# A two-layer decoder step: normalised and mixed rows turned by DMA instead of by TensorE

## The chip, the cores and the metric

The kernel runs on one core of one Trainium2 chip, as one program with one launch. The metric is the device time of an execution in microseconds (us). Its engines are TensorE (PE in the profile), VectorE (DVE), ScalarE (ACT), GpSimd (POOL), which here loads weights, and SyncE (SP), which here issues nearly all other DMAs. Each engine works its own instructions strictly in the order of its queue and waits on semaphores.

## The reference

2048 prompt rows and 32 sample rows (8 sequences of 4) of width 1024 pass through two layers. Each layer normalises the rows, projects them, runs attention with a window of 128 on one group of columns and retention on another, gates both and adds an output projection:

```python
h = rms_norm(x, norm_g)
p = jnp.einsum('ntd,de->nte', h, w_in)
qa, ka, va, ga, qb, kb, vb, gb = jnp.split(p, offs, axis=-1)
...
attn = swa_prompt(qa, ka, va, sinks[l])
ret, S = retention_prompt(qb, kb, vb)
...
mixed = jnp.concatenate([jax.nn.silu(ga) * attn, jax.nn.silu(gb) * ret], axis=-1)
return x + jnp.einsum('nte,ed->ntd', mixed, w_out)
```

Caches, retention states and the rows after both layers are returned, all in float32.

## The kernel before

The rows are cut into 17 steps: 16 tiles of 128 prompt rows and one of the 32 sample rows. `T0`, `T1`, `S` (the sample rows) and `T2` are the first steps of the stages behind A, `F` is the last. A layer has four stages with a projection each, in this order: A (attention, 1280 columns of `w_in`), B0 and B1 (two heads of retention each, 1024 columns), O (`w_out`, 1024 columns). Every stage runs its 17 steps with all 8 blocks of 128 input channels.

Products are made in float16 with both operands split in a high and a low half; three matmuls (high x high, high x low, low x high) stand for one (`proj`, L449). The weights of a stage arrive in float32 in `w_a` or `w_b` and are split in place: ScalarE writes a chunk's high half (`w_high`, L1477), VectorE its low half (`w_low`, L847), and since the halves go over raw columns, chunk after chunk waits for the other engine. Ahead of this stand the largest magnitude of every block (`w_absmax`, L830) and a scale from them (`w_scale`), with a reduction over the partitions on GpSimd between.

The stationary operand of a matmul has channels on partitions, while rows arrive with tokens on partitions. So rows have to be turned. Before, TensorE does it: eight float32 turns of 128 x 128 into two PSUM banks (`tr8`, L648), from where ScalarE copies the high halves (`hi`, L1613) and VectorE subtracts them for the low halves (`lo`, L1164). This is done for `h`, the normalised rows, into `hT`, which holds the halves of all rows of a layer; and for `mixed`, scaled per row, into `mT`, which holds two tiles.

- **Prologue** (before layer 0's A): 17 tiles of x are loaded four at a time into `x4`; ScalarE squares a tile and sums it (L1631), VectorE makes the reciprocal root in a chain of dependent small operations (`h_rstd_pair`, L815 to L821, a pair of tiles at once), ScalarE scales the tile (L1642), TensorE turns it, ScalarE and VectorE make the halves. From the pair of tiles 6 and 7 on, one or two blocks of the weights are split after each pair. The order is written out by hand.
- **Output stage** O: per step SP loads the tile's `mixed` rows and x rows, VectorE finds the largest magnitude of each `mixed` row (L1147), ScalarE scales the rows (L1608), TensorE turns them (`o_Tm`) while it projects an earlier tile, and VectorE adds the product to x (`o_add`, L1191). SP stores the sum. In layer 0 the sum is also layer 1's input: its rows are squared, scaled, turned (`h_T`) and split here, and the weights of layer 1's A are loaded, scaled and split (`w_low` in `o_step`).

The order of TensorE's work in a step is fixed by `step2`: four half pieces of 12 matmuls (block halves of the two 512-column pieces) with a list of other work behind each.

## Time and profile before

| | us |
|---|---|
| median of 3 runs | 2054.8 (2054.79 to 2057.21) |
| the profiled execution | 2057.81 |
| its span, first to last instruction | 2055.3 |
| TensorE busy in the span | 1915.4 (93%) |
| VectorE busy | 1451.5 (71%) |
| ScalarE busy | 782.3 (38%) |
| first projection matmul (layer 0, A) | 113.26 |
| first projection matmul of layer 1's A | 1094.41 |

A window names a stretch of the span and tells how long each engine was busy in it. The view in order of time gives for each instruction its start and duration, and in brackets how long its engine was idle before it and what ended that. Matmuls are pipelined, so the start of one group to the start of the next is the better measure of a group than its own duration. The mean granted clock of TensorE over the execution is 0.976 of its full 2.4 GHz.

### The profile page before, as it was taken

The page shows a single profiled execution, that of the slowest core. Times are in us where ns is not written, and L with a number is a line of the kernel's source. Part 1 is how long each engine was busy: PE and PEld are TensorE (multiplying, and loading weights), DVE is VectorE, ACT ScalarE, POOL GpSimd, SP SyncE. Part 2 cuts the span into 40 slices and gives each one's busy share as a digit, 9 for nine tenths or more (in the row PEclk, how much of TensorE's full clock was granted, in tenths as well). Part 3 has the DMA queues.
Part 4 walks back from the last instruction along what each step waited for, and adds up shares of the span by engine and source line. Part 5 has one row for each costly group of instructions (what it writes and reads, how often), then busy time and mean ns, then how long its engine had stood idle before and what let it go on. Part 6 is the DMA issues. An engine that isn't in the chain of part 4 may idle for free.

```text
span 2055.3 us, 38859 instructions
## 1 busy us (share of the span) xinstructions
PE 1915.4 (93%) x12808; PEld 1111.9 (54%) x12808; DVE 1451.5 (71%) x5064; ACT 782.3 (38%) x1977; POOL 67.7 (3%) x108
## 2 busy tenths in 40 slices
PE   2279999999999999999998999999999999999999
PEld 2246565555555555554554655565555555555454
DVE  6548999987665676668874799999766567666342
ACT  5634555552222223234653445555322221223121
POOL 4000000010000000030001000000000000000000
PEclk9589999999999999999999999999999999999999
DMA  8631000021100210053333000001210021002442
GB/s 277 235 106 28 16 16 10 15 74 60 31 10 10 96 60 10 13 190 115 131 124 123 28 15 11 15 13 34 80 50 10 13 96 60 10 10 91 144 153 92
DMA packets 68283, 137.52 MB, mean 67 GB/s; under 512 B 9808, under 2 KB 40720, under 8 KB 67888
## 3 DMA queue, kind: packets, MB, share of 16 engines
q1 hardware_dynamic: 58464, 100.76, 14.3%
q0 software_dynamic: 9728, 35.66, 5.1%
q8 instruction: 43, 0.70, 0.1%
q14 instruction: 48, 0.39, 0.1%
HBM read 97.27 MB, written 49.68 MB: 71 GB/s over the span
## 4 chain that ended last, share of the span: by engine, by line
PE 40%; DVE 12%; issue 2%; ACT 2%; DMA 1%; DVEq 0%; SPq 0%; ACTq 0%
PE PA L461 16%; PE PB L461 15%; DVE r L997 2%; DVE r L973 1%; DVE mix L1037 1%; DVE w_mx L830 1%; PE OB L626 1%; PE S L607 1%; PE TK L596 1%; ACT r L1541 1%; PE S L642 1%; PE X L648 1%; PE OB L633 1%; PE X L559 1%; PE TK L648 1%
## 5 line engine op out<-in xcount | busy, mean ns | idle before, releaser
L461 PE MATMUL PA<-w_a,hT 128*128 128x512 f16 (+1 forms) x1920 | 403.1, 360 | 8.1 <-DVE land L951 8.1
L461 PE MATMUL PB<-w_a,hT 128*128 128x512 f16 (+1 forms) x1920 | 402.1, 359 | 0.0
L461 PEld LDWEIGHTS PA<-w_a,hT 128*128 (+1 forms) x1920 | 185.3, 99 | 181.3 <-DVE land L951 9.0
L461 PEld LDWEIGHTS PB<-w_a,hT 128*128 (+1 forms) x1920 | 184.6, 98 | 178.1 <-issue 10.5
L1541 ACT ACTIVATE r<-r,nm,unqk 128x256 f32<-128x256 f32 x256 | 150.5, 589 | 116.2 <-DVE sd L1005 116.2
L1599 ACT ACTIVATE r<-OB 128x128 f32<-128x128 f32 (+1 forms) x136 | 36.3, 272 | 386.5 <-PE S L642 360.1
L461 PE MATMUL PA<-w_b,hT 128*128 128x512 f16 x768 | 179.3, 384 | 0.0
L461 PE MATMUL PA<-w_b,r 128*128 128x512 f16 x768 | 177.1, 382 | 1.9 <-DVE r L1191 1.6
L461 PE MATMUL PB<-w_b,hT 128*128 128x512 f16 x768 | 176.3, 379 | 0.0
L461 PE MATMUL PB<-w_b,r 128*128 128x512 f16 x768 | 173.8, 379 | 0.0
L1086 DVE TENSOR_TENSOR r<-S,t_dec 128x256 f32<-128x256 f32 x64 | 27.1, 424 | 153.6 <-PE S L607 153.5
L461 PEld LDWEIGHTS PA<-w_b,r 128*128 128x128 f16 x768 | 75.2, 98 | 87.6 <-issue 3.1
L461 PEld LDWEIGHTS PA<-w_b,hT 128*128 (+1 forms) x768 | 75.5, 99 | 86.5 <-issue 6.3
L461 PEld LDWEIGHTS PB<-w_b,r 128*128 128x128 f16 x768 | 75.0, 98 | 86.2
L461 PEld LDWEIGHTS PB<-w_b,hT 128*128 (+1 forms) x768 | 74.8, 98 | 77.2 <-issue 0.4
L997 DVE CUSTOM_DVE_ANT_0 r<-S,t_ma 128x256 f32<-128x256 f32 x256 | 93.2, 420 | 8.2 <-DVE rs L821 6.9
L1554 ACT ACTIVATE r<-X 128x512 f16<-128x512 f32 x128 | 69.5, 595 | 45.5 <-PE X L559 45.5
L973 DVE SCALAR_TENSOR_TENSOR r<-X,r 128x512 f16<-128x512 f32 x128 | 82.0, 682 | 4.6 <-ACT r L1554 4.6
L648 PE MATMUL TK<-eye,r 128*128 128x128 f32 (+1 forms) x156 | 27.0, 302 | 52.0 <-DVE hT L1164 27.8
L847 DVE SCALAR_TENSOR_TENSOR w_a<-w_a,w_gs (+2 forms) x80 | 55.6, 695 | 23.4 <-ACT w_a L1477 23.0
L1117 DVE SCALAR_TENSOR_TENSOR r<-r,S 128x128 f32<-128x128 f32 x120 | 29.1, 284 | 59.2 <-PE S L642 59.2
L559 PE MATMUL X<-eye,r 128*128 128x128 f32 x544 | 70.7, 273 | 0.0
(239 smaller groups left out, 3036.1 us busy)
## 6 DMA issues: line engine op xcount, KB each, us to landing
out<-r SPq DMA_DIRECT2D x40, 512.0 KB, 2.6
r<-mixed SPq DMA_DIRECT2D x32, 512.0 KB, 4.5
r<-out SPq DMA_DIRECT2D x32, 512.0 KB, 3.5
r<-in_x_prompt SPq DMA_DIRECT2D x16, 512.0 KB, 6.1
w_b<-in_w_in POOLq DMA_DIRECT2D x16, 512.0 KB, 9.0
mixed<-mix SPq DMA_DIRECT2D x32, 256.0 KB, 2.0
w_a<-in_w_in POOLq DMA_DIRECT2D x16, 512.0 KB, 8.1
mixed<-mix SPq DMA_DIRECT2D x64, 128.0 KB, 1.8
```

Source lines behind the costliest of these rows:

```text
L461: last = nc.tensor.matmul(out[0:s.rows, 0:n], lhs, w16(ph, k, p, wpart), start=(k == 0 and part == 0 and wpart == 0), stop=(k == KT - 1 an ...
L559: last = nc.tensor.transpose(XX[q // 4][:, (q % 4) * P:(q % 4 + 1) * P], prob[:, q * P:(q + 1) * P], eye[:, :])
L596: last = nc.tensor.transpose(TK[:, i * r:(i + 1) * r], land[0:r, b, i * P:(i + 1) * P], eye[0:r, 0:r])
L648: last = nc.tensor.transpose(banks[k // 4][:, (k % 4) * P:(k % 4) * P + r], src[0:r, k * P:(k + 1) * P], eye[0:r, 0:r])
L847: V.scalar_tensor_tensor(out=w16(kind, k, c, 1), in0=raw(kind, k, c), scalar=w_gs[:, run(k, 1)], in1=w16(kind, k, c, 0), op0=ALU.mult, op1 ...
L973: last = V.scalar_tensor_tensor(out=pT16[:, 1, c], in0=XX[q][:, :], scalar=P_TOP, in1=pT16[:, 0, c], op0=ALU.mult, op1=ALU.subtract)
L997: last = V.tensor_tensor_reduce(out=prob[:, h * 256:(h + 1) * 256], in0=SS[h // 2][:, (h % 2) * 256:(h % 2) * 256 + 256], in1=m, scale=1.0 ...
L1086: V.tensor_tensor(stm, S0[:, 0:256], t_dec[:, h:h + 2, :].rearrange("p h n -> p (h n)"), ALU.mult).then_inc(b_dm, 1)
L1117: last = V.scalar_tensor_tensor(out=x, in0=x, scalar=lam(h0 + h) ** P, in1=S1[:, h * P:(h + 1) * P], op0=ALU.mult, op1=ALU.add)
L1541: A.activation(x, x, ACT.Exp, scale=unqk[:, 0:1], bias=nm[:, g, h:h + 1], accum_out=rsum[:, g, h:h + 1])
L1554: last = A.activation(pT16[:, 0, c], XX[q][:, :], ACT.Copy, scale=P_TOP)
L1599: last = A.activation(osq[0:r, h * P:(h + 1) * P], OB[0:r, h * P:(h + 1) * P], ACT.Square, accum_out=oss[0:r, h:h + 1])
```

## The change

TensorE no longer turns `h` or `mixed`. The halves are made with tokens on partitions, in SBUF, and SP turns both halves of a tile with one transposing DMA (`dma_start_transpose`) of 128 x 2048 two-byte values, 512 KB, straight into `hT` or `mT`.

- **Prologue:** tiles of x arrive in a ring of six (`px`), which with the halves' two buffers (`ph`) lies in `w_b`. `p_squares` and `p_high` run on ScalarE, `p_rstd` (up to four tiles in one chain) and `p_low` on VectorE, `p_T` on SP. The weights' chunks and the tiles are interleaved one by one in an order written out by hand. A tile's high half waits for the turn two tiles back. GpSimd loads B0's weights only after all turns have landed, since they go where the ring was; SP loads the caches and copies x behind the last turn.
- **Output stage:** `o_mscale` goes; `o_mhi` makes a tile's high half from the scaled rows in one ScalarE instruction, `o_mlo` the low half in one VectorE instruction; `mixed_T` turns them. `x_high`, `x_low` and `h_T` (now on SP) do the same for the next layer's rows, through one buffer `xh`, which lies in `land`. SP's order in a step is new. `load_mixed` runs one step further ahead. The weights of layer 1's A are loaded two pieces later and their maxima and split come one step later.
- The reciprocal root of single tiles has two dependent operations per Newton step instead of three (`rsqrt1`).
- The loops over the one first layer are written as plain Python loops.

```diff
+RSQRT1_LINKS = 2 + 2 * NEWTON
...
+RING = 6
+GROUPS = ((0, 1), (1, 2), (3, 4), (7, 4), (11, 4), (15, 2))
 CV0 = 7
+CVO = 8
...
-            def tr8(src, banks, r):
-                for k in range(KT):
-                    last = nc.tensor.transpose(banks[k // 4][:, (k % 4) * P:(k % 4) * P + r],
-                                               src[0:r, k * P:(k + 1) * P], eye[0:r, 0:r])
-                return last
...
+                none = [[], [], [], []]
                 pe.wait_ge(w_lo, wparts(L, "O"))
+                step2("O", L, T0, [[lambda: b_ST("B1", L, F)], [lambda: b_OS("B1", L, F)], [], []])
+                step2("O", L, T1, none)
                 proj_sample("O", L)
+                with pe.Fori(0, (STEPS - 3) // 2) as i:
+                    for c in (3, 4):
+                        step2("O", L, mid(c, i), none)
...
+            def rsqrt1(ch, x, y, t):
+                ch(V.tensor_scalar(y.bitcast(I32), x.bitcast(I32), 1, None, ALU.logical_shift_right))
+                V.tensor_scalar(x, x, -0.5, None, ALU.mult)
+                ch(V.tensor_scalar(y.bitcast(I32), y.bitcast(I32), -1.0, MAGIC, ALU.mult, ALU.add))
+                for _ in range(NEWTON):
+                    ch(V.tensor_scalar(t, y, y, x, ALU.mult, ALU.mult))
+                    ch(V.tensor_scalar(y, t, 1.5, y, ALU.add, ALU.mult))
...
             def o_mlo(L, s):
-                m = mT[s.par]
-                lo(o_hi, 2 * (L * STEPS + s.v), m_banks(s), s.rows,
-                   lambda e, q: m[:, 4 * q:4 * q + 4, e, 0:s.rows]).then_inc(o_lo, 1)
+                r, b, m = s.rows, s.par, mh_of(s)
+                v.wait_ge(o_hi, L * STEPS + s.v + 1)
+                V.scalar_tensor_tensor(out=m[0:r, 1, :], in0=mxt[0:r, b, :], scalar=minv[0:r, b:b + 1],
+                                       in1=m[0:r, 0, :], op0=ALU.mult, op1=ALU.subtract).then_inc(o_lo, 1)
+            def x_low(L, s):
+                r, b = s.rows, s.par
+                v.wait_ge(x_hi, hn(L, s) + 1)
+                V.scalar_tensor_tensor(out=xh[0:r, 1, :], in0=xt_[0:r, b, :], scalar=xy[0:r, b:b + 1],
+                                       in1=xh[0:r, 0, :], op0=ALU.mult, op1=ALU.subtract).then_inc(x_lo, 1)
...
+            w_scale(0, "A")
+            for q in range(KT):
+                w_low(0, "A", q, 0)
+                if q in (0, 2, 3):
+                    p_low({0: 5, 2: 7, 3: 9}[q])
+                if q == 4:
+                    p_rstd(4)
+                if q == 6:
+                    p_low(14)
...
+            p_low(15)
+            p_low(16)
...
-            def o_mscale(L, s):
-                r, b, n = s.rows, s.par, L * STEPS + s.v
-                act.wait_ge(o_sc, n + 1)
-                if not s.sample:
-                    act.wait_ge(o_tm, n)
-                A.activation(msc[0:r, :], mxt[0:r, b, :], ACT.Copy, scale=minv[0:r, b:b + 1]).then_inc(o_ms, 1)
             def o_mhi(L, s):
-                act.wait_ge(o_tm, L * STEPS + s.v + 1)
-                m = mT[s.par]
-                hi(m_banks(s), s.rows, lambda q: m[:, 4 * q:4 * q + 4, 0, 0:s.rows], o_hi)
+                r, b = s.rows, s.par
+                act.wait_ge(o_sc, L * STEPS + s.v + 1)
+                if s.fixed and s.c in (1, SAMPLE_AT):
+                    act.wait_ge(o_tm[1 - b], mt_count(L, s - 1) + 16)
+                elif not (s.fixed and s.c == 0):
+                    act.wait_ge(o_tm[b], mt_count(L, s))
+                A.activation(mh_of(s)[0:r, 0, :], mxt[0:r, b, :], ACT.Copy, scale=minv[0:r, b:b + 1]).then_inc(o_hi, 1)
+            def p_high(n):
+                r, c = (NS if n == 0 else P), p_col(n)
+                act.wait_ge(h_rs, n + 1)
+                if n > 1:
+                    act.wait_ge(h_in[n % 2], 16 * (n // 2))
+                A.activation(ph[0:r, n % 2, 0, :], px[0:r, n % RING, :], ACT.Copy,
+                             scale=py[0:r, c:c + 1]).then_inc(x_hi, 1)
...
-                    pool.wait_ge(dve_piece, L * PIECES + PIECE0[after] + 1)
+                    pool.wait_ge(dve_piece, L * PIECES + PIECE0[after] + (3 if kind == 'A' else 1))
+                    if kind == "B0" and L == 0:
+                        all_h(pool, -1)
...
+            def p_T(n):
+                s = Step(n)
+                sp.wait_ge(x_lo, n + 1)
+                sp.dma_start_transpose(hT[:, :, :, hcols(s)].rearrange("p e k t -> p (e k) t"),
+                                       ph[0:s.rows, n % 2, :, :].rearrange("p e n -> p (e n)")
+                                       ).then_inc(h_in[n % 2], 16)
...
+                for n in range(STEPS):
+                    p_T(n)
+                    if n + RING < STEPS:
+                        load_px(n + RING)
+                    for dst, src in loads[max(n - 5, 0) * each:max(n - 4, 0) * each]:
                         sp.dma_start(dst, src).then_inc(c_ld, 16)
...
+                def mixed_T(s):
+                    if s.fixed and s.c == 1:
+                        alone(sp, b_o, bn("B1", L, F) + 1)
+                    elif not s.sample and not (s.fixed and s.c == 0):
+                        old = T0 if s.fixed and s.c == SAMPLE_AT + 1 else T1 if s.fixed and s.c == SAMPLE_AT + 2 else s - 2
+                        alone(sp, pe_piece, piece("O", L, old, 1) + 1)
+                    alone(sp, o_lo, L * STEPS + s.v + 1)
+                    sp.dma_start_transpose(mT_of(s), mh_of(s)[0:s.rows, :, :].rearrange("p e n -> p (e n)")
+                                           ).then_inc(o_tm[s.par], 16)
+                def h_T(s):
+                    alone(sp, x_lo, hn(L, s) + 1)
+                    sp.dma_start_transpose(hT[:, :, :, hcols(s)].rearrange("p e k t -> p (e k) t"),
+                                           xh[0:s.rows, :, :].rearrange("p e n -> p (e n)")
+                                           ).then_inc(h_in[s.par], 16)
...
+                def store_y(s):
                     sp.wait_ge(dve_piece, piece("O", L, s, 1) + 2)
                     sp.dma_start(xs(s, ys, ysm), xt_[0:s.rows, s.par, :]).then_inc(y_out[s.par], 16)
-                    if loads:
-                        alone(sp, y_out[s.par], 16 * (L * (9 - s.par) + s.half + 1))
-                        if not last:
-                            sp.wait_ge(h_xn, hn(L, s) + 1)
-                        load_x(L, s + 2, ys, ysm)
-                for c in range(3):
+                    if not last:
+                        h_T(s)
+                def o_step(s):
+                    if not s.sample and not (s.fixed and s.c == STEPS - 1):
+                        mixed_T(s + 1)
+                    if not (s.fixed and s.c >= STEPS - 3):
+                        sp.wait_ge(o_lo, L * STEPS + (s + 1).v + 1)
+                        load_mixed(L, s + 3)
+                    if s.fixed and s.c == STEPS - 2 and not last:
+                        load_caches(L + 1)
+                    p = s - 1
+                    store_y(p)
+                    if not (s.fixed and s.c == STEPS - 1):
+                        alone(sp, y_out[p.par], 16 * (L * (9 - p.par) + p.half + 1))
+                        load_x(L, s + 1, ys, ysm)
+                    if s.fixed and s.c == 1:
+                        mixed_T(T2)
```

On TensorE, at the start of layer 0's output stage, before (`PA`, `PB`, `TK`, `S`, `X`, `OB` are PSUM banks, `r` holds `mT`):

```order
L461 MATMUL PA<-w_b,r 128x512 x24
L461 MATMUL PB<-w_b,r 128x512 x12
L648 MATMUL TK<-eye,r 128x32 x4
L648 MATMUL S<-eye,r 128x32 x4
L461 MATMUL PB<-w_b,r 128x512 x12
L461 MATMUL PA<-w_b,r 128x512 x12
L648 MATMUL X<-eye,r 128x128 x8
L461 MATMUL PA<-w_b,r 128x512 x12
L648 MATMUL TK<-eye,r 128x128 x4
L648 MATMUL S<-eye,r 128x128 x4
L485 MATMUL PB<-w_b,r 32x256 x96
```

The same place after:

```order
L658 MATMUL S<-r,land 128x128 x2
L478 MATMUL PA<-w_b,r 128x512 x24
L478 MATMUL PB<-w_b,r 128x512 x24
L478 MATMUL PA<-w_b,r 128x512 x24
L502 MATMUL PB<-w_b,r 32x256 x96
```

The three groups of eight turns between the matmuls of T0, T1 and S are gone, and the two pieces of T1 stand behind one another.

On SP, in an output step of layer 0, before (`out` holds the rows, `mixed` the mixed rows in HBM; the second `r` rows are x and `mixed` in SBUF), with the semaphores waited for:

```order
L1875 DMA r<-mixed 128x1024 [waits mix_out1,mix_out0,o_scaled]
L2006 DMA out<-r 128x1024 [waits dve_piece]
L1852 DMA r<-out 128x1024 [waits y_out1,h_normed]
L2006 DMA out<-r 128x1024 [waits dve_piece]
L1852 DMA r<-out 128x1024 [waits y_out0,h_normed]
```

After (`x_lo` and `o_lo` count finished low halves of `h` and of `mixed`):

```order
L1958 DMA_TRANSPOSE r<-r 128x16x128 [waits pe_piece,o_lo]
L1855 DMA r<-mixed 128x1024 [waits mix_out0,mix_out1,o_lo]
L2004 DMA out<-r 128x1024 [waits dve_piece]
L1964 DMA_TRANSPOSE hT<-land 128x16x128 [waits x_lo]
L1832 DMA r<-out 128x1024 [waits y_out1]
```

Each step has gained two turns, one ahead of its loads and one between the store of the rows and the load of the next x.

On VectorE, in the prologue, before (a pair of tiles and the weights' chunks after it; `hT` rows are the low halves):

```order
L1164 TENSOR_TENSOR hT<-TK,hT 128x4x128 [waits h_hi]
L1164 TENSOR_TENSOR hT<-S,hT 128x4x128 [waits h_hi]
L1164 TENSOR_TENSOR hT<-X,hT 128x4x128 [waits h_hi] x2
L847 SCALAR_TENSOR_TENSOR w_a<-w_a,w_gs 128x512 [waits w_hi]
L847 SCALAR_TENSOR_TENSOR w_a<-w_a,w_gs 128x256 [waits w_hi]
L847 SCALAR_TENSOR_TENSOR w_a<-w_a,w_gs 128x512 [waits w_hi] x2
L847 SCALAR_TENSOR_TENSOR w_a<-w_a,w_gs 128x256 [waits w_hi]
L847 SCALAR_TENSOR_TENSOR w_a<-w_a,w_gs 128x512 [waits w_hi]
L1210 TENSOR_SCALAR xms<-xss 128x2 [waits h_squares]
```

After (L1198 is `p_low`, `w_b` the place of the ring and of the halves):

```order
L824 SCALAR_TENSOR_TENSOR w_a<-w_a,w_gs 128x512 [waits w_hi]
L1198 SCALAR_TENSOR_TENSOR w_b<-w_b,py 128x1024 [waits x_hi]
L824 SCALAR_TENSOR_TENSOR w_a<-w_a,w_gs 128x256 [waits w_hi]
L824 SCALAR_TENSOR_TENSOR w_a<-w_a,w_gs 128x512 [waits w_hi]
L1198 SCALAR_TENSOR_TENSOR w_b<-w_b,py 128x1024 [waits x_hi]
L824 SCALAR_TENSOR_TENSOR w_a<-w_a,w_gs 128x512 [waits w_hi]
L1198 SCALAR_TENSOR_TENSOR w_b<-w_b,py 128x1024 [waits x_hi]
```

Low halves of tiles now stand between the chunks of the weights, in places where VectorE had nothing but the next chunk.

## Rows read from the trace of the kernel before

**Rows 1.** page: span, busy tenths in 40 equal slices, granted clock
```profile
span 2055.3 us, 38859 instructions
...
PE   2279999999999999999998999999999999999999
...
PEclk9589999999999999999999999999999999999999
```

**Rows 2.** windows: stretch, length, busy us (instructions) of each engine, clock, DMA share, GB/s
```profile
80.00:100.00 20.00, 4.21 (x18) 3.16 (x17) 12.08 (x41) 14.10 (x24) 0.00 (x0) 0.50 0.91 308
```

**Rows 3.** order in time, prologue: start, us, engine, line, operation [idle, releaser]
```profile
61.78 1.13 ACT L1642 ACTIVATE r<-r,xy 128x1024 f32<-128x1024 f32 x1
...
69.01 1.28 DVE L1164 TENSOR_TENSOR hT<-X,hT 128x512 f16<-128x512 f32 x2
...
71.58 0.48 DVE L847 SCALAR_TENSOR_TENSOR w_a<-w_a,w_gs 128x256 f16<-128x256 f32 x1 [0.64 <-ACT w_a L1477]
...
72.92 0.75 DVE L847 SCALAR_TENSOR_TENSOR w_a<-w_a,w_gs 128x512 f16<-128x512 f32 x1 [0.85 <-ACT w_a L1477]
...
77.11 1.13 ACT L1642 ACTIVATE r<-r,xy 128x1024 f32<-128x1024 f32 x1
```

**Rows 4.** order in time: a root chain, the weights' scale, the first projection
```profile
14.99 0.17 DVE L1210 TENSOR_SCALAR xms<-xss 128x2 f32<-128x2 f32 x1 [3.49 <-ACT r L1631]
...
17.51 0.17 DVE L1213 TENSOR_SCALAR xy<-xy 128x2 f32<-128x2 f32 x1
...
46.41 0.23 DVE L856 TENSOR_SCALAR w_gs<-g_cur,w_s 128x8 f32<-128x8 f32 x1
...
113.26 8.16 PE L485 MATMUL PA<-w_a,hT 128*32 128x512 f16 x72 [4.63 <-DVE hT L1164]
```

**Rows 5.** order in time, TensorE in a step of layer 0's output stage
```profile
994.79 2.75 PE L461 MATMUL PB<-w_b,r 128*128 128x512 f16 x12
...
997.38 2.75 PE L461 MATMUL PA<-w_b,r 128*128 128x512 f16 x12
...
999.97 0.60 PE L648 MATMUL TK<-eye,r 128*128 128x128 f32 x4
...
1000.84 2.75 PE L461 MATMUL PA<-w_b,r 128*128 128x512 f16 x12
```

**Rows 6.** windows: output stage of layer 0, two steps, and of layer 1
```profile
957.00:970.50 13.50, 12.18 (x66) 6.31 (x64) 11.89 (x30) 5.50 (x8) 0.35 (x1) 1.00 0.31 115
...
994.95:1007.06 12.11, 12.11 (x65) 6.51 (x64) 9.46 (x28) 7.40 (x12) 0.00 (x0) 1.00 0.33 130
...
1923.16:1934.40 11.24, 11.24 (x58) 5.61 (x56) 4.37 (x9) 2.23 (x3) 0.00 (x0) 1.00 0.41 134
```

**Rows 7.** weight maxima: one group by line, the first of B0 in time
```profile
L830 DVE TENSOR_REDUCE w_mx<-w_a 128x1 f32<-128x1280 f32 x16 | 22.7, 1477 | 0.0
...
178.77 2.33 DVE L830 TENSOR_REDUCE w_mx<-w_b 128x1 f32<-128x1024 f32 x2
```

**Rows 8.** DMA issues (KB, us to landing), SP's queue in time, chain
```profile
out<-r SPq DMA_DIRECT2D x40, 512.0 KB, 2.6
...
r<-mixed SPq DMA_DIRECT2D x32, 512.0 KB, 4.5
...
1003.79 0.33 SPq L1852 DMA_DIRECT2D r<-out  x1
...
1110.72 5.34 SPq L1948 DMA_DIRECT2D out<-land  x16
...
898.95 8.76 DMA r<-mixed
```

**Rows 9.** order in time, TensorE at the start of layer 0's output stage
```profile
891.68 5.34 PE L461 MATMUL PA<-w_b,r 128*128 128x512 f16 x24
```

**Rows 10.** order in time, from layer 0 to layer 1
```profile
1102.66 0.16 DVE L1254 COPY sk<-sk_all 128x8 f32<-128x8 f32 x1
...
1111.46 2.74 PE L461 MATMUL PA<-w_a,hT 128*128 128x256 f16 x12 [5.49 <-DVE land L951]
```

More of the change, by code:

```diff
@@ L882, in a_land_q @@
                 v.wait_ge(act_piece, apiece("A", L, s, 0) + 1)
+                if s.first and L > 0:
+                    all_h(v, L - 1)
                 q = land[0:r, b, 0:A_W].rearrange("p (h d) -> p h d", d=A_DIM)
@@ L1492, in a_kv @@
                 act.wait_ge(pe_piece, piece("A", L, s, 1) + 1)
+                if s.first and L > 0:
+                    all_h(act, L - 1)
                 if s.fixed and s.c == 2:
@@ L1631, in h_squares @@
[L1631 to L1640 removed]
+                act.wait_ge(dve_piece, piece("O", L, s, 1) + 2)
@@ L1670, in layer @@
+            p_high(15)
+            p_high(16)
             def layer(L, last):
@@ L1809, in layer @@
                     h_squares(L, F)
-                    h_norm(L, F)
-                    h_hi_part(L, F)
-            with act.Fori(0, DEPTH - 1) as L:
+                    x_high(L, F)
+            for L in range(DEPTH - 1):
                 layer(L, False)
@@ L2013, in layer @@
-                for c in range(3):
+                    if not last:
+                        h_T(s)
[14 more added lines that the diff above has]
+                        mixed_T(T2)
@@ L2014, in layer @@
+                for c in range(1, 4):
                     o_step(mid(c))
[L2015 to L2016 removed]
+                with sp.Fori(0, (STEPS - 9) // 2) as i:
+                    for c in (4, 5):
                         o_step(mid(c, i))
[L2018 to L2022 removed]
```

471 lines of the change are left out of this document (195 added, 276 removed).

## The prediction

> **What bounds the kernel now.** I read the 40 slices of the span first [rows 1]: TensorE is full, 9 tenths or (once) 8, in all slices but the first three, which have 2, 2 and 7. So the change has two places to gain: the stretch ahead of the first projection, and TensorE's time inside the full slices. The granted clock in the same view is at 5 tenths of 2.4 GHz, its 1.2 GHz level, in the second slice, where TensorE only turns blocks now and then. The windows come next: from 80 to 100 us TensorE is busy 4.21 of 20 us, VectorE 12.08, ScalarE 14.10 [rows 2], so no engine is full and a chain sets the pace. The order in time shows it: the scaling of one tile by ScalarE (L1642) recurs after 77.11 - 61.78 = 15.33 us for two tiles; between lie TensorE's turns, their copies out, VectorE's low halves and the serial weight split, in which each 512-column chunk costs VectorE 0.75 us of work and 0.85 us of waiting for ScalarE [rows 3]. The first projection starts at 113.26 us [rows 4]. In the output stages TensorE sets the pace: 12 matmuls each 2.59 us (994.79 to 997.38 to 999.97), eight float32 turns 0.87 us (999.97 to 1000.84) [rows 5]; a step of 48 matmuls and two turns fills its 12.11 us window, in layer 1 with one turn its 11.24 us [rows 6].
>
> **Output stages.** All 34 groups of eight turns leave layer 0 (17 of `mixed`, 17 of `h`), 17 leave layer 1. At 0.87 us each [rows 5] that is 29.6 and 14.8 us, less some 0.5 us for the 32-row tiles: 29 and 14.5. A step is then 4 x 2.59 = 10.4 us, if VectorE, ScalarE and the new DMAs fit in it. VectorE: it was busy 9.46 us in a step with weight split [rows 6]. The two subtractions over 512 columns (1.28 us together [rows 3]) become one over 1024; from 0.48 us at 256 columns and 0.75 at 512 [rows 3] that is 0.75 + 2 x 0.27 = 1.29 us, nothing won or lost. The shorter reciprocal root drops three of its dependent operations, 0.6 us at 0.19 each (14 take 14.99 to 17.68 [rows 4]). That leaves 8.9 of 10.4 us. ScalarE, 7.40 us [rows 6], loses more and is no bound. In the two steps with three weight maxima (1.48 us each [rows 7]; moved one step later) VectorE was busy 11.89 of 13.50 us [rows 6]; with 11.3 left it sets these steps, and they give 0.8 instead of 1.7 us: 2 us less in all. Loading of the next weights waits 2 pieces longer on GpSimd (about one step); the maxima move with it, so I cost it at nothing; if it were late, VectorE and then TensorE would wait for the maxima, 1 us for 1 us.
>
> The new price is the turning DMA, **T**: 512 KB from SBUF to SBUF with its two halves, on SP. The trace has none. Below stands a plain 512 KB transfer: issue 0.33 us, landing in 2.6 us as a store and 4.5 us as a load [rows 8]; less than an issue it can't be, since SP gives it an instruction. Above stands a turn handed out as 16 blocks of 128 columns: 16 issues took 5.34 us [rows 8]. A crowded 512 KB load took 8.76 us [rows 8], and I keep that as the far end. I take 3.5 us, between the two rows that are nearest in size. At that price SP has 2 x 3.5 + 4 x 0.35 = 8.4 us to do in a 10.4 us step of layer 0, and 4.6 us in layer 1. In a step, SP first issues `mixed`'s turn for the next tile, then waits for the rows' sum to store `y`, then for `x_lo`, and behind that wait stand h's turn, the load of x and the next tile's `mixed` turn. TensorE needs a `mixed` turn one whole step after its buffer came free, 10.4 us; so with T = 3.5 SP may be some 6 us late. At the stage's start there is less: T1's turn waits until the B1 state matmuls have run, and TensorE reaches T1 only 24 matmuls, 2 x 2.59 = 5.2 us, later (the state matmuls end where the row at 891.68 begins [rows 9]); with 3.5 us it fits, with 5.34 plus a queue it doesn't. I put 3 us in layer 0 and 2 us in layer 1 on these first steps. Layer 0 gives 29 - 2 - 3 = **24 us**, layer 1 14.5 - 2 = **12.5 us**.
>
> A rule of the Trainium skill bears on T. Advanced Engine Details and Errata, X-Bar Transpose (TRN2), says that a transposing DMA runs as fast as an ordinary one; by that T is the plain rows' 2.6 to 4.5 us, and the sum stays as above. No run here shows it yet.
>
> **Prologue.** Without TensorE a tile goes: squares and high half on ScalarE, low half on VectorE (1.29 us), turn on SP. VectorE's work up to the weights' scale is what it was less some 3 us (three root chains instead of five at 2.7 us; five low halves instead of four tiles' subtractions), and its waits for turned blocks go; the scale came at 46.41 us [rows 4], I take 43. From there VectorE has 24 weight chunks, 16 x 0.75 + 8 x 0.48 = 15.8 us, ten low halves, 12.9 us, and three root chains of 2.7 us, 8.1 us [rows 3, 4]: 36.8 us. The low halves and chains now fill 13 of the 24 gaps of 0.85 us; 11 stay, 9.4 us. The projection starts at 43 + 46 + 1 = 90 us instead of 113.3: **23 us**. The last two low halves come behind the last chunk and are hidden by the sample rows' projection (8.16 us [rows 4]). The turns pace this too: `p_high(14)`, ahead of the last weight chunks, needs the turn of tile 12. SP gets its first tile at about 19 us (17.68 plus a low half); 13 turns and some 30 loads at 0.33 us [rows 8] make 13 T + 10 us, and 10 us of landing, high half and last chunks follow: 39 + 13 T, that is 85 us at T = 3.5, and 108 us at 5.34. The move also puts the load of B0's weights, the caches and the copy of x behind the last turn: B0's first maxima run 65 us after the first projection (178.77 [rows 7]), so some 60 us of delay stay covered, and each us beyond would be a us lost. TensorE starts at its low clock either way, since the row of the 8.16 us projection already follows a stretch at 0.50 of full clock [rows 2, 4].
>
> **Between the layers.** VectorE reaches the next layer's constants at 1102.66, and TensorE waits for it until 1111.46 [rows 10]. The last tile's path loses TensorE's turn, two copies and 0.6 us of chain, but gets the turn DMA, which only step 1's landing waits for, later: **2 us**.
>
> **The sum.** 24 + 12.5 + 23 + 2 = 61.5 us. The profiled execution took 2057.8 us, 2.5 us more than its span of 2055.3 [rows 1] and 3.0 more than the median of the runs; 2054.8 - 61.5 = **1993 us**. With every stall at nothing and a projection at 84 us it is 29 + 14.5 + 29 + 3 = 75.5, 1979 us.
>
> **Rivals.**
> (a) The turn goes in pieces, T about 5.34 us. In layer 0 SP needs 2 x 5.34 + 1.4 = 12.1 us a step, no less than TensorE's 12.11 now; the prologue gives 5 us, layer 1 its 12.5, the change of layers 2: 2054.8 - 19.5 = **2035 us**. For it speaks that `hT` is written in 256-byte runs; against it that one instruction issues the whole turn.
> (b) Slower than before: the turns serialise on SP's queue with T above some 5.8 us. Every us of T beyond (a) costs 13 us in the prologue and 2 x 16 = 32 in layer 0's output stage, 45 in all; 19.5 / 45 = 0.43, so from T = 5.8 us the kernel is slower. Midway between 5.34 and the crowded load's 8.76, at 7.05, it takes 2035 + 1.7 x 45 = **2112 us**. For it speaks that the weights' load and three plain 512 KB transfers share each step; against it that a step's window shows the DMA engines busy 0.33 of the time [rows 6]. The Trainium skill has a rule in this direction: VectorE: DVE Perf Modes, The three transpose paths, gives a DMA turn of 128 x 128 two-byte values 1309 ns, against 390 for TensorE; 16 blocks one after another would be an estimated 21 us, and the kernel far above 2112 us. No run here shows it.
> (c) VectorE becomes the bound of layer 0's output stage: waits inside its order bring the eight split steps to 11.2 us and the maxima steps to what they were: 8 x 0.8 + 2 = 8 us less, **2001 us**. For it: 8.9 of 10.4 us are work. Against it: it may lag a step behind TensorE.
>
> **How the numbers follow.** Forecast 0.47 (1979 to 2005), (c) 0.10, (a) 0.17 (2013 to 2050), a T between (a) and (b) that leaves the time within 0.2% 0.03, (b) 0.23. About 0.2% is what a measurement can tell from no change, 4 us. Faster is 0.47 + 0.10 + 0.17 = 0.74, same 0.03, slower 0.23. From 1975 to 2062 us hold the first four and some 0.04 of (b): 0.81. The forecast's own range is 1979 to 2005.
>
> **What would show it.** The SP queue's rows of the turn and the time between issue and landing give T: 2.6 to 4.5 us for the forecast, above 5.8 for (b). The first sample projection at 84 to 95 us shows the prologue right; after 105 us the turns pace it. Layer 0's output windows should show steps of 10.4 us with TensorE full; steps of 12 us or more with TensorE waiting for a landed turn mean (a) or (b), with VectorE full mean (c). Wrong would be the forecast if the 8.9 us of VectorE don't hold, or if T grows when two turns and three transfers of one step meet.

## The result, and the profile after

The changed kernel took 2035.9 us (median of 4 runs, 2034.4 to 2038.9) against 2056.0 of the kernel before (4 runs beside it): ratio 0.9904, with an interval of 0.9887 to 0.9921. It is faster by 20 us, a third of the 62 us forecast. That is outside the forecast's own range, 1979 to 2005 us; the wide range, 1975 to 2062, holds it only because rival (a), 2013 to 2050, is in it. The profiled execution took 2038.9 us. The page of after (what [rows 1] is of before), with the mean busy share of the DMA engines in tenths as its last row:

```profile
span 2037.1 us, 37300 instructions
...
PE   0078999999999999995998999999999999999999
...
PEclk9999999999999999997999999999999999999999
DMA  9883000012100210049997100000310021002864
```

The last row of before:

```profile
DMA  8631000021100210053333000001210021002442
```

Three things differ from [rows 1]: the first three slices of TensorE are 0, 0, 7 (before 2, 2, 7), one slice in the middle has fallen to 5 (917 to 968 us, the start of layer 0's output stage), and the DMA engines stand at 9, 8 and 8 tenths in the first three slices (before 8, 6 and 3) and at 9 in three slices of layer 0's output stage (before 3). Cut at the same instructions in both traces, the span divides so:

| stretch | before, us | after, us | gain | forecast |
|---|---|---|---|---|
| start to first projection | 113.26 | 111.71 | 1.6 | 23 |
| to layer 0's output stage (first PA pieces with `mT`) | 778.42 | 783.93 | -5.5 | 0 |
| layer 0's output stage, to layer 1's first projection | 202.73 | 196.82 | 5.9 | 24 |
| change of layers, to A's first prompt piece | 17.05 | 15.02 | 2.0 | 2 |
| the rest of layer 1 | 943.84 | 929.62 | 14.2 | 12.5 |

The gains add up to the 18.2 us between the two spans. The rows that answer to the last of [rows 4] and of [rows 10], the first projection and the first prompt piece of layer 1:

```profile
111.71 7.17 PE L502 MATMUL PA<-w_a,hT 128*32 128x512 f16 x72 [111.71 <-DVE w_a L824]
...
1107.48 2.74 PE L478 MATMUL PA<-w_a,hT 128*128 128x256 f16 x12 [4.37 <-DVE land L930]
```

Layer 1 and the change of layers came as forecast. In order of time, TensorE in a step of layer 1's output stage, and the view of windows (columns as in [rows 6]) for three such steps:

```profile
1908.40 5.34 PE L478 MATMUL PA<-w_b,r 128*128 128x512 f16 x24
1913.58 5.34 PE L478 MATMUL PB<-w_b,r 128*128 128x512 f16 x24
1918.76 5.34 PE L478 MATMUL PA<-w_b,r 128*128 128x512 f16 x24
```

```profile
1908.40:1939.48 31.08, 31.08 (x146) 14.11 (x144) 13.33 (x21) 3.45 (x3) 0.00 (x0) 1.00 0.74 216
```

A step is 10.36 us with TensorE full, where before it was 11.24 [rows 6]. The gain that is missing lies in the first three stretches. For layer 0's output stage the view of windows shows, of after and of before, the whole stage:

```profile
895.64:1092.46 196.82, 168.17 (x842) 74.80 (x840) 148.80 (x362) 68.67 (x92) 16.59 (x25) 0.94 0.94 231
```

```profile
891.68:1094.41 202.73, 193.21 (x1091) 102.29 (x1088) 150.22 (x442) 99.09 (x156) 10.87 (x17) 0.99 0.40 141
```

The turns took TensorE from 193.2 to 168.2 us of work, as they should, but the DMA engines (last share) went from 0.40 to 0.94. This share is the time of all packets, added up, over 16 engines and the stretch. It can come out above 1, and the same transfers don't always add up to the same (0.94 x 196.8 = 185 us in this stage, 199 in the kernel with the weights in eight pieces below), so a price read from it is rough. In order of time, SP's queue at the stage's start, then TensorE there:

```profile
902.32 1.20 SPq L1958 DMA_TRANSPOSE r<-r  x1
...
909.55 13.20 SPq L1964 DMA_TRANSPOSE hT<-land  x1
922.87 0.51 SPq L1832 DMA_DIRECT2D r<-out  x1
923.57 10.51 SPq L1958 DMA_TRANSPOSE r<-r  x1
...
941.58 2.07 SPq L1964 DMA_TRANSPOSE hT<-land  x1
```

```profile
911.39 2.80 PE L502 MATMUL PB<-w_b,r 128*32 128x256 f16 x96
936.21 7.92 PE L478 MATMUL PA<-w_b,r 128*128 128x512 f16 x24 [22.02 <-DMA r<-r]
```

h's first turn stood 13.20 us on SP (L1964), the load of x went out only behind it, the `mixed` turn of T2 behind both stood 10.51 us (L1958), and TensorE sat idle for 22.02 us until that turn had landed. In that time the windows show the DMA engines at a share of 1 or more and, at the end, TensorE's granted clock (ahead of the share) at 0.50, its 1.2 GHz level:

```profile
915.00:925.00 10.00, 0.00 (x0) 0.00 (x0) 0.00 (x0) 0.19 (x1) 4.62 (x8) 0.63 1.00 246
925.00:935.00 10.00, 0.00 (x0) 0.00 (x0) 0.33 (x1) 0.00 (x0) 0.00 (x0) 0.50 1.17 171
```

GpSimd had issued layer 1's weights, 5.24 MB, from 903.4 to 919.6 us. In the prologue ScalarE (L1628 is `p_high`) shows the recurring wait:

```profile
70.00 1.15 ACT L1628 ACTIVATE w_b<-w_b,py 128x1024 f16<-128x1024 f32 x1 [3.88 <-DMA hT<-w_b]
75.67 1.15 ACT L1628 ACTIVATE w_b<-w_b,py 128x1024 f16<-128x1024 f32 x1 [3.91 <-DMA hT<-w_b]
92.25 1.15 ACT L1628 ACTIVATE w_b<-w_b,py 128x1024 f16<-128x1024 f32 x1 [4.06 <-DMA hT<-w_b]
99.90 1.15 ACT L1628 ACTIVATE w_b<-w_b,py 128x1024 f16<-128x1024 f32 x1 [4.44 <-DMA hT<-w_b]
```

Each high half waited about 4 us for the landing of the turn two tiles back. At the start of stage A it is a small store that ScalarE waits for; in the chain, the last of the 16 stores of keys and values took 35 us:

```profile
167.05 0.37 ACT L1490 ACTIVATE r<-PB,cs_A 128x128 f32<-128x128 f32 x1 [9.55 <-DMA out<-land]
```

```profile
131.94 35.03 DMA out<-land
```

Last, h's turn in layer 0's output stage by its tile (issue on SP, minimum, median and maximum in ns), the stores of rows (KB, median us to landing; 2.6 in [rows 8]) and the load of B0's weights in layer 0, between 95 and 300 us:

```profile
L1964 SPq DMA_TRANSPOSE hT<-land x17: 1215/2682/13195, 909.6 to 1098.6; - x17
```

```profile
out<-r SPq DMA_DIRECT2D x40, 512.0 KB, 4.7
w_b<-in_w_in POOLq DMA_DIRECT2D x8, 512.0 KB, 38.5
```

### The profile page after: what moved, and what is told of

Its sections match the earlier page's. It is cut to its first block, busy times and chain, and to the rows that moved or that the text cites. A ratio compares the mean times of both kernels' runs of the same rounds, so it can differ in the third digit from the quotient of the medians.

```text
span 2037.1 us, 37300 instructions
## 1 busy us (share of the span) xinstructions
PE 1843.5 (90%) x12264; PEld 1040.9 (51%) x12264; DVE 1447.0 (71%) x4903; ACT 716.8 (35%) x1841; POOL 68.7 (3%) x108
## 2 busy tenths in 40 slices
DMA packets 203573, 171.51 MB, mean 84 GB/s; under 512 B 145104, under 2 KB 176016, under 8 KB 203184
## 4 chain that ended last, share of the span: by engine, by line
PE 57%; DVE 25%; issue 6%; DMA 5%; ACT 4%; SPq 2%; DVEq 1%; ACTq 0%
PE PA L478 23%; PE PB L478 23%; DVE r L976 4%; DMA out<-land 2%; DVE mix L1016 2%; DVE r L952 2%; DMA hT<-w_b 2%; DVE w_mx L807 2%; ACT r L1532 2%; PE S L623 1%; PE OB L642 1%; PE TK L612 1%; PE S L658 1%; PE OB L649 1%; PE X L575 1%
## 5 line engine op out<-in xcount | busy, mean ns | idle before, releaser
L502 PE MATMUL PA<-w_a,hT 128*32 128x256 f16 (+1 forms) x336 | 18.1, 322 | 112.6 <-DVE w_a L824 111.7
L1602 ACT ACTIVATE r<-r,minv 128x1024 f16<-128x1024 f32 (+1 forms) x34 | 39.1, 1151 | 139.8 <-DVE minv L1128 133.2
```

What stands on the lines that cost most here:

```text
L1602: A.activation(mh_of(s)[0:r, 0, :], mxt[0:r, b, :], ACT.Copy, scale=minv[0:r, b:b + 1]).then_inc(o_hi, 1)
```

## The experiments

An interval of a ratio is about 0.0017 to either side, some 3.5 us, and layer 0's output stage alone differs by up to 4 us from one execution of the same code to the next (196.8 us in after; 192.4 and 194.9 us in two kernels below that don't touch it). The way from the first projection to that stage differs as much (780.4 to 784.7 us in the seven kernels with the same work up to there, after among them with 783.9; of before there is one profile, 778.4). So the stretch in the trace is read beside the time.

**Weights in eight pieces.** GpSimd issues one block of layer 1's weights per half step:

```diff
             for k in range(KT):
                 s = w_ld[k // 4]
+                if pace is not None:
+                    eng.wait_ge(dve_piece, pace + k // 1)
```

> The changed kernel with one edit: GpSimd issues the eight blocks of layer 1's A weights one per half step of VectorE (a wait ahead of each block), where the changed kernel issues all eight in 15.7 us from 903 us on. Theory W: the 22 us in which TensorE waits for T2's turn come from this burst, which fills the DMA engines while h's first turn (13.20 us on SP) and T2's turn (10.51 us) are issued; then both turns fall to 1.5 to 4 us, the stall to under 3 us, and the time to about 2036 - 20 = 2016 us (2012 to 2021). Rival S: the stall is the stage's start itself, SP's order of store, h turn, load of x and T2's turn, whatever else is in flight; then the stall stays at 18 to 22 us and the time at 2032 to 2038 us.

2036.4 us (2034.0 to 2039.7), ratio 0.9903 [0.9887, 0.9920]: nothing won. But the stall was not left where it was, it was cut in two. TensorE in order of time, and the window of the whole stage:

```profile
929.17 6.99 PE L480 MATMUL PA<-w_b,r 128*128 128x512 f16 x24 [16.36 <-DMA r<-r]
960.37 6.76 PE L480 MATMUL PA<-w_b,r 128*128 128x512 f16 x24 [8.66 <-DMA r<-r]
```

```profile
894.00:1093.00 199.00, 169.79 (x844) 75.80 (x843) 148.89 (x362) 68.49 (x91) 16.58 (x25) 0.93 1.00 228
```

Each part of the load stopped a turn (h's turns at 924.4 and 951.9 us took 9.61 and 14.72 us), and the share is 1.00 over the stage. So neither theory stands as written: the load is involved (four blocks went out from 902 to 922 us, the sample rows' pieces being short, and four from 941 to 955), and its being one burst isn't the point.

**Weights two pieces earlier.**

```diff
-  pool.wait_ge(dve_piece, L * PIECES + PIECE0[after] + (3 if kind == 'A' else 1))
+  pool.wait_ge(dve_piece, L * PIECES + PIECE0[after] + 1)
```

> The changed kernel with one edit: the load of layer 1's A weights is issued two pieces earlier, where the kernel before had it (its first issue at 886 us there, 903 in the changed kernel). Theory W (the burst slows whatever turn meets it): the turns of T1 and S, issued at 896 and 902 us, now take 5 us and more and TensorE waits for T1's turn instead; h's first turn at 909 us is free of it and takes under 5 us; the wait for T2's turn falls under 8 us; the time is 2020 to 2034 us. Rival S: the wait for T2's turn stays at 18 to 22 us and the time at 2032 to 2038 us.

2031.4 us (2030.4 to 2032.8), ratio 0.9881 [0.9865, 0.9898]. TensorE now waits 12.34 us for T1's turn and 3.51 us for T2's; the stall has moved with the load, as theory W says, and the stage takes 192.4 us, which is within what it differs by anyway.

**Half of h's turn.** Only the high half of h is turned in layer 0's output stage:

```diff
-  sp.dma_start_transpose(hT[:, :, :, hcols(s)].rearrange("p e k t -> p (e k) t"),
-                         xh[0:s.rows, :, :].rearrange("p e n -> p (e n)")
+  sp.dma_start_transpose(hT[:, 0, :, hcols(s)],
+                         xh[0:s.rows, 0, :]
```

> The changed kernel with h's turn in layer 0's output stage cut to the high half (256 instead of 512 KB); the low half of layer 1's input is left out, so this kernel computes less. Theory E (the DMA engines are the bound of this stage: their share is 0.94 over its 196.8 us where it was 0.40 over 202.7 us, so a turn costs 104 / 33 = 3.1 us of all of them, and the weights' load on top finds no room): 17 x 1.5 = 26 us less for the engines, share under 0.85, stalls of TensorE for turns under 10 us in place of 23, time 2014 to 2024 us. Rival S (order and latency at the stage's start: store, h turn, x load, T2's turn one after another on SP): the stall stays above 15 us and the time at 2030 us or more.

2033.6 us (2031.5 to 2036.5), ratio 0.9892 [0.9875, 0.9908]; the stall is 21.09 us and the rival's number holds. What it means is read from SP's queue:

```profile
911.11 1.37 SPq L1964 DMA_TRANSPOSE hT<-land  x1
912.60 0.51 SPq L1832 DMA_DIRECT2D r<-out  x1
913.29 18.99 SPq L1958 DMA_TRANSPOSE r<-r  x1
```

h's turn is now short, but T2's turn stands 18.99 us in its place. The stall comes in the first three steps, before what is saved in all 17 adds up. Theory E had the engines nearly right (share 0.88 over the stage for under 0.85) and was wrong on when.

**Both edits at once.**

> The changed kernel with both edits that did little alone: h's turn in layer 0's output stage cut to the high half (computes less), and the load of the next weights issued block by block. Theory W2: the pacing alone could not help, because every later step was full too (share 1.00 over the whole stage); the halved turn alone could not, because the burst met the first steps (share 0.88 over the stage, 1.05 to 1.15 from 915 to 935 us); together they spread the load over steps with room, waits for turns fall under 10 us and the time to 2017 to 2026 us. Rival S: each does nothing, both together do nothing: 2030 us or more.

2025.8 us (2019.7 to 2027.8), ratio 0.9862 [0.9846, 0.9879]. Two edits that won 0 and 2 us alone win 10 together: the wait for T2's turn is 6.96 us, and the stage 178.5 us in the profiled execution (2019.7 us, the fastest of four).

**No load of the weights.** The kernel leaves the load out: GpSimd zeroes the place and loads 2 of 128 partitions, so layer 1 computes with zeros for nearly all of these weights.

```diff
-  load_weights(G, kind, nl)
+  if kind == "A":
+      G.memset(w_a[:, :], 0.0).then_inc(zeroed, 1)
+      pool.wait_ge(zeroed, 1)
+  load_weights(G, kind, nl, 2 if kind == "A" else P)
```

> The changed kernel without the load of layer 1's A weights: GpSimd sets their place to zero and loads 2 of 128 partitions, so that 0.08 instead of 5.24 MB move; layer 1's results are left out of account. Takes the suspected cost away. Theory W2 (the load finds no room between two turns and three plain transfers a step: the DMA engines were at a share of 1.00 and 1.17 from 915 to 935 us, whether the load came in one burst, in eight pieces or with h's turn halved): TensorE's waits for turns fall from 23 to under 4 us, the stage from 195 to 176 to 183 us, the time to 2014 to 2021 us. Rival S (the stage's start, without regard to the load): waits over 15 us, time 2030 us or more.

2017.1 us (2013.8 to 2018.3), ratio 0.9818 [0.9802, 0.9835]. TensorE's wait for T2's turn, and the window of the stage:

```profile
914.69 7.90 PE L479 MATMUL PA<-w_b,r 128*128 128x512 f16 x24 [3.86 <-DMA r<-r]
```

```profile
892.27:1068.45 176.18, 167.86 (x843) 74.89 (x840) 148.76 (x362) 68.56 (x92) 22.45 (x26) 0.98 0.91 229
```

The stall is 3.86 us, the 3 us that the forecast had set for it, and the stage takes 176.2 us: 26.6 us less than before, more than the forecast's 24 (the profiled execution, 2013.8 us, is the fastest of four, 3 us under the median). Theory W2 holds. The DMA engines are still at 0.91, 9.4 us a step. So 17 steps with two turns and three plain transfers leave them 16 us in the stage, and the load, 0.94 x 196.8 - 0.91 x 176.2 = 25 us of their time, has no place in it.

**One turn more.** In layer 1's output stage, from the fourth step on, a second turn that nobody waits for:

```diff
+  if last and not (s.fixed and s.c < 3):
+      sp.dma_start_transpose(hT[:, :, :, hcols(s + 1)].rearrange("p e k t -> p (e k) t"),
+                             w_a[:, 0:1024].bitcast(F16)).then_inc(h_in[s.par], 16)
```

> The changed kernel with one turn more (512 KB, from the place of w_a to the place of hT, that nothing reads any more) in each step of layer 1's output stage from the fourth on, right behind the mixed turn. It measures the price of a turn where TensorE sets the pace alone. By the shares of the traces (0.68 against 0.38 over this stage) a turn keeps all DMA engines busy for 3 us, a plain transfer of its size 1.5 us. Theory E: the share of a step rises from 0.74 by about 0.29 to 0.97 or more, steps become 10.4 to 11.0 us, and the time rises by 0 to 9 us. Rival (a turn costs what a plain transfer costs): share 0.85 or 0.9, steps stay 10.36 us.

2053.0 us (2046.5 to 2056.6, 10 runs), ratio 0.9987 [0.9976, 0.9998]: 17 us lost, more than either number. Three steps in a window:

```profile
1966.54:2002.28 35.74, 31.61 (x145) 13.83 (x145) 13.15 (x21) 3.44 (x3) 0.00 (x0) 1.00 0.87 221
```

The engines work 0.87 x 11.91 = 10.4 us a step instead of 0.74 x 10.36 = 7.7: the added turn is 2.7 us of their time. A step became 11.9 us, though, at a share of 0.87: TensorE waits some 1.4 us in each for the `mixed` turn. SP's rows show why (L2013 is the added turn):

```profile
1967.84 0.36 SPq L2004 DMA_DIRECT2D out<-r  x1
1972.82 0.34 SPq L1832 DMA_DIRECT2D r<-out  x1
1973.79 2.52 SPq L1958 DMA_TRANSPOSE r<-r  x1
1976.47 1.78 SPq L2013 DMA_TRANSPOSE hT<-w_a  x1
1978.63 0.80 SPq L1855 DMA_DIRECT2D r<-mixed  x1
1979.69 0.36 SPq L2004 DMA_DIRECT2D out<-r  x1
```

SP issues the store of the rows, waits for its landing (4.6 us in the median) before it loads the next x, and only behind that issues the next `mixed` turn. With one more turn this round trip takes 11.85 us from store to store, more than TensorE's 10.36, and the chain of work in this stretch runs over SP and these landings alone. So SP's order sets what this kernel lost. Neither theory had that, and the run doesn't show at what share the DMA engines would set the pace.

**The prologue's tables on another queue.** The 27 loads move from SP to GpSimd:

```diff
-  for dst, src in loads[max(n - 5, 0) * each:max(n - 4, 0) * each]:
-      sp.dma_start(dst, src).then_inc(c_ld, 16)
...
+  for dst, src in loads:
+      pool.dma_start(dst, src).then_inc(c_ld, 16)
```

> The changed kernel with one edit: the 27 loads of tables and sinks go from SP's queue, three behind each turn, to GpSimd's queue behind the first weights. Theory Q (SP's queue paces the prologue: turn 3.5, load of x 0.58, three tables 1.4 us, 5.4 us a tile): a tile costs SP 4.1 us, and the first projection comes 8 to 12 us earlier, at 100 to 104 us instead of 111.7, and the time is 2024 to 2029 us. Theory D (the DMA engines are full, SP's issue only waits for them) and theory B (two buffers for the halves: high half, low half, turn and its landing run after one another, about 8 us for a round): the same bytes and the same buffers, so the first projection moves by less than 3 us and the time stays within 2032 to 2038 us.

2033.1 us (2031.2 to 2034.9), ratio 0.9892 [0.9875, 0.9908]; the first projection comes at 112.37 us. SP's queue doesn't pace the prologue; the 2.8 us lie in layer 0's output stage (192.4 us), which the edit doesn't touch.

**Four buffers for the halves.**

```diff
-  ph = w_b[:, RING * 1024:(RING + 2) * 1024].bitcast(F16).rearrange("p (b e n) -> p b e n", b=2, e=2)
+  ph = tuple(v[:, o:o + 1024].bitcast(F16).rearrange("p (e n) -> p e n", e=2) for v, o in (
+      (w_b, RING * 1024), (w_b, (RING + 1) * 1024), (r1, 2048), (r1, 3072)))
...
-  if n > 1:
-      act.wait_ge(h_in[n % 2], 16 * (n // 2))
+  if n > 3:
+      act.wait_ge(p_in[n % 4], 16 * (n // 4))
```

> The changed kernel with one edit: four buffers for the halves of a tile instead of two in the prologue (the two more lie in a place that nothing uses there), so that a tile's high half waits for the turn four tiles back. Theory B (landing and buffers set the pace): ScalarE no longer waits for landings (3.9 to 4.4 us each before six of the high halves), and the first projection comes 6 to 10 us earlier, at 102 to 106 us; the time is 2026 to 2030 us. Theory D (the DMA engines are full up to about 85 us, at a share of 0.8 to 1.06): only the rounds behind 85 us get shorter, the first projection comes at 105 to 109 us, the time is 2029 to 2033 us. Theory Q (SP's queue): under 3 us, 2033 to 2038 us.

2024.9 us (2024.0 to 2026.6), ratio 0.9854 [0.9837, 0.9870]. The first projection, and the window ahead of it:

```profile
99.32 8.16 PE L517 MATMUL PA<-w_a,hT 128*32 128x512 f16 x72 [99.32 <-DVE w_a L839]
```

```profile
20.00:99.00 79.00, 0.00 (x0) 0.00 (x0) 52.88 (x111) 40.90 (x62) 1.04 (x1) 1.00 0.91 219
```

12.4 us earlier, more than theory B's 6 to 10. From 40 us on ScalarE waits for no turn's landing any more; now it waits for tiles of x (3.96 us before its row at 76.56), with the DMA engines at 0.91.

**Four buffers and half the turn.** As above, and only the high halves are turned in the prologue.

> Four buffers for the halves in the prologue, as in the run before with that edit, and only the high half of each tile turned there (256 instead of 512 KB; the low half of layer 0's input is set to zero, so this kernel computes less). With four buffers the first projection came at 99.3 us with the DMA engines at a share of 0.91 from 20 to 99 us. Theory D (what is left against the forecast's 90 us is the DMA engines' time): 16 turns x 1.5 us = 24 us less for them, the share falls to 0.7 or less, tiles of x arrive earlier, and the first projection comes at 86 to 93 us; the time is 2011 to 2019 us. Rival (the order of ScalarE's and VectorE's work and the weights' scale at 45 us set it): the first projection stays at 96 to 100 us, the time at 2022 to 2027 us.

2016.7 us (2013.5 to 2018.8), ratio 0.9807 [0.9791, 0.9824]; the first projection comes at 93.61 us and the share from 20 to 92 us is 0.75. This lies between the two numbers: of the 9 us by which 99.3 exceeds the forecast's 90, the halved turns give back 5.7. What holds the other 3.6 us wasn't tried; ScalarE still waits 1.67 us for a tile of x, so it need not be the order of the work. That theory D's number wasn't reached is also a miss.

**The old prologue with the new output stages.** TensorE turns h in the prologue as before, the rest is the changed kernel.

> The prologue of the kernel before (TensorE turns, x in a ring of four, B0's weights, the copy of x and the caches where they were) with the output stages of the changed kernel. It isolates the new prologue. By the two traces the new prologue brings the first projection 1.6 us and the first prompt pieces 2.0 us earlier, and the way from there to layer 0's output stage is 5.9 us longer. Theory M (the 5.9 us come from what the prologue moved: B0's weights, caches and copy of x now run under stage A and delay the 16 small stores of keys and values): with the old prologue they go, and the time is 2036 - 4 = 2032 us (2030 to 2034). Rival: the 5.9 us come from something else in the change (code of the loops, other orders) and stay: 2037 to 2040 us.

2030.0 us (2029.0 to 2033.2), ratio 0.9880 [0.9863, 0.9896]. From the first projection to the output stage it takes 774.9 us, 3.5 less than before, 9.0 less than after and 5.5 less than the least of the seven kernels named above. So theory M's number holds, and the new prologue, as it was made, cost some 6 us more than it gave.

**Copies behind the small stores.**

```diff
+  if L == 0:
+      sp.dma_start(ys, xp).then_inc(xy_cp, 16)
...
   store_mix("A", L, Step(0))
```

> The changed kernel with one edit: SP issues the copy of x to its place and the copies of the caches behind the 16 small stores of the sample rows' keys and values in layer 0's stage A instead of ahead of them. Theory M: the stores, of which the last now lands 35 us after its issue, land in under 15 us, ScalarE's waits for them (9.5 and 8.3 us at the start of stage A) shrink to a few us, and the time falls by 3 to 6 us to 2030 to 2033 us. Rival: it is the load of B0's weights (4.2 MB, landing 38.5 us) alone that delays them; then the time falls by less than 2 us.

2033.8 us (2033.0 to 2036.8), ratio 0.9900 [0.9883, 0.9916]. The way from the first projection to the output stage falls from 783.9 to 779.6 us, ScalarE's 9.55 us wait for a store is gone, and B0's weights land in

```profile
w_b<-in_w_in POOLq DMA_DIRECT2D x8, 512.0 KB, 8.9
```

instead of 38.5 us. The mechanism shows in the trace: it is the copies ahead of the stores, not B0's weights alone, that made them late. The gain is not clear of the spread, though: 2 us of time, between theory M's 3 to 6 and the rival's under 2, and 779.6 us lies 0.8 under the least of the seven kernels.

**Two versions put together.** First four edits: four buffers, earlier weights, tables on GpSimd, later copies.

> The changed kernel with four edits: four buffers for the halves in the prologue (alone 11 us), the weights' load two pieces earlier (alone 4.5 us), the tables on GpSimd's queue (alone 2.8 us, and with four buffers SP's 5.4 us a tile is the next limit) and the copies behind the small stores (3 to 6 us expected). Theory: the edits sit in three separate stretches (prologue, start of stage A, layer 0's output stage), so they add up, except the tables, which are worth 0 to 5 us here: 2036 - 11 - 4.5 - 4 - 2 = 2014 us (2010 to 2019). Rival: the earlier start of stage A only moves its wait for B0's weights and the small stores, and half of the prologue's gain is lost: 2020 to 2025 us.

2018.9 us (2018.4 to 2019.8), ratio 0.9823 [0.9807, 0.9840], at the upper end: the tables gave nothing here either (first projection at 100.80). Then four buffers, earlier weights, and no copy of x at all, layer 0 reading x from the input:

```diff
-  sp.dma_start(ys, xp).then_inc(xy_cp, 16)
-  sp.dma_start(ysm, xsm).then_inc(xy_cp, 16)
...
-  load_x(L, s + 1, ys, ysm)
+  load_x(L, s + 1, *x_of(L))
```

> A version meant to beat both kernels: the changed kernel with four buffers for the halves in the prologue (alone 11 us), the weights' load of layer 1 two pieces earlier (alone 4.5 us, of which run to run differences of the stage may be half), and without the copy of x: layer 0's output stage reads x from the input instead of from a copy (16 MB of traffic less under the start of stage A, so the 16 small stores land in under 20 instead of 31 us). Theory M: 2036 - 11 - 3 - 5 = 2017 us (2013 to 2021). Rival: the small stores wait for B0's weights anyway, no gain there: 2021 to 2025 us.

2017.4 us (2014.9 to 2019.4), ratio 0.9818 [0.9802, 0.9834]: faster than the changed kernel by 18 us and than the one before by 37. ScalarE has no wait for a small store left (the 31 us that I gave these stores in the expectation is the landing of a copy issued beside them; the stores' own 35 us stand in the chain above). The way to the output stage is 777.7 us. That stage still takes 191.1 us at a DMA share of 0.95.

## Why the prediction was wrong

**The step that failed most: what a turn asks of the DMA engines.** The forecast priced a turn on SP's queue and by its landing, and took the engines as free, "a step's window shows the DMA engines busy 0.33 of the time". The issue time it took, 3.5 us, is near the rows (2.7 us in the median of h's turns, 3.1 us in that of the prologue's), and the landing of 4 to 5 us is too. But a turn keeps all engines busy for one and a half times to twice as long as a plain transfer: a step of layer 1 went from 0.41 x 11.24 = 4.6 us of their time [rows 6] with three plain transfers to 0.74 x 10.36 = 7.7, so 3.1 us a turn against 1.5. The added turn above gives 2.7. The packets of the three steps at 1908.40 us, added up by size in the trace, give 2.4 us for the turn's own (2,048 of 256 bytes at 18.9 ns, over 16 engines) against 1.6 for a plain transfer's (128 of 4 KB at 198 ns); what the turn adds to its neighbours is not in that. In layer 0, 0.33 x 12.11 = 4.0 us [rows 6] and two turns of 2.7 to 3.1 us make 9.4 to 10.2 of the step's 10.4 us; without the weights' load 9.4 were measured. Even with a plain transfer's 1.5 us for each turn the engines would have stood at 7.1 of 10.4 us a step, and the 5.24 MB of weights that fall into the first steps would have asked for a term of their own. The forecast named the danger in its last sentence and gave it no price.

**Layer 0's output stage: 5.9 instead of 24 us.** The term "I put 3 us in layer 0 and 2 us in layer 1 on these first steps" was 23 us in layer 0. With the load taken away it is 3.86 us and the stage's gain is 26.6, so the other terms hold: steps are 10.4 to 10.8 us, but for two of the three steps with weight maxima, at 12.1 and 12.5 us, where VectorE was busy 11.67 and 11.96 us; it had been taken at 11.3. The loading ("I cost it at nothing") was what cost. Rival (c), VectorE as the bound of all split steps, didn't come.

**The prologue: 1.6 instead of 23 us.** VectorE's work is as forecast (the weights' scale at 45.1 us for 43), but from there to the first projection it took 66.6 instead of 47 us. The forecast saw that a high half waits for the turn two tiles back, and counted it for `p_high(14)` alone, as a matter of SP's pace, 39 + 13 T. ScalarE met that wait at six high halves after the scale, 18.9 us in all (1.94, 0.65, 3.88, 3.91, 4.06 and 4.44), nearly all of the 19.6; and as one in-order queue holds the high halves of tiles and of weights, VectorE's chunks waited with it (3.5 to 4.9 us in four places). Four buffers take this away. Behind it stand the DMA engines again: 16 turns of 2.4 to 3.1 us are 39 to 50 us of their time in a stretch that already loads x and the weights, and halving the turns gave 5.7 us more.

**From there to the output stage: 5.5 us lost instead of none.** "Some 60 us of delay stay covered" is right for B0's weights, whose first maxima run at 180.86 us without a wait, but what the moved transfers delay was forgotten: 16 stores of 2 KB that stand behind the copies on SP's queue, for which ScalarE waits 9.55 us. With the old prologue the loss is gone (774.9 us). Of the 5.5 us, some 2 to 6 by the spread, the late copies give back 4.3 in one profile; the rest is open.

**The rest.** Layer 1 (14.2 for 12.5: the first steps lost nothing) and the change of layers (2.0) were right. Rival (a) names almost the time measured, 2035 us, but not for its reason, so that the nearness is luck: the turn isn't handed out in pieces on SP, and layer 0's stage didn't keep its old pace; it lost 22 us in one place. Its hint, the 256-byte runs of `hT`, does show, as the size of a turn's packets. The rule cited, that transposing DMAs run as fast as ordinary ones (the Trainium skill, Advanced Engine Details and Errata, X-Bar Transpose (TRN2)), doesn't hold here: 2.4 to 3.1 against 1.5 us of engine time for 512 KB. Nor do 16 blocks take an estimated 21 us by the other rule (VectorE: DVE Perf Modes, The three transpose paths); they land in 4 to 5 us.

## What to carry to other kernels

Before work is moved to DMA, sum the engines' time per stage, with every load that falls into it, as one sums an engine's instructions; a share of 0.33 is no free capacity until the new transfers are priced in engine time and not only by issue and landing. Where such a transfer stands on a chain, give it as many buffers as its landing takes tiles, and look what else waits in the in-order queue behind its wait: a wait for a store's landing ahead of the next turn makes a loop that can set the pace by itself. What runs under cover can still be late for somebody: a small store behind large copies waits with them, here up to 35 us.

## What was unexpected of the hardware

A turning DMA's issue on SP is elastic: 1.2 us in the best case, 2.7 in the median of h's turns, 13.2 and 19.0 us while 5.24 MB of weights were under way; plain 512 KB transfers behind it were issued in 0.3 to 0.8 us in the same stretch. So a turn that is held up holds up what stands behind it on its queue. After TensorE's 22 us stall its granted clock stood at 0.50, its 1.2 GHz level, and the next 24 matmuls took 7.92 instead of 5.34 us, which adds 2.6 us to the stall; they took 7.90 us behind the stall of 3.86 us too, where the granted clock was 0.50 from 914.7 to 918.0 us. And 68 turns (four of them of 32 rows) raised the packets under 512 bytes from 9,808 to 145,104, some 2,000 of 256 bytes a turn.
